# Contracting selector matmuls over the rows that hold data (4 or 8) instead of 128, without the zero fills

**Trace summary.** How to read it: one execution, slowest core, us unless ns; L and a number is a source line. 1 busy time by engine, 2 the same in 40 slices (tenths; PEclk the granted TensorE clock), 3 DMA queues, 4 the chain that set the end, 5 groups by cost and what they waited for, 6 DMA issues and landing times.

```text
span 1621.8 us, 22758 instructions
## 1 busy us (share of the span) xinstructions
PE 1542.8 (95%) x8400; PEld 1340.7 (83%) x8400; DVE 1173.6 (72%) x1247; ACT 917.6 (57%) x887; POOL 78.5 (5%) x90
## 2 busy tenths in 40 slices
PE   7999999999999989998989999999999999999994
PEld 6798978999999989885878788787878878787883
DVE  4666566555445697665468888888988888898887
ACT  4334443434334552232257777877777787777775
POOL 0013100000000000202020000000000000000002
PEclk9989989999999998897979999999999999999997
DMA  8577523797455521434199999999999999999994
GB/s 226 132 117 152 99 68 117 217 298 225 132 146 169 157 87 53 124 105 136 51 352 338 339 395 352 395 388 356 393 352 395 357 394 388 357 393 350 394 341 124
DMA packets 264513, 403.85 MB, mean 249 GB/s; under 512 B 15251, under 2 KB 148671, under 8 KB 264322
## 3 DMA queue, kind: packets, MB, share of 16 engines
q1 hardware_dynamic: 253040, 372.89, 68.1%
q0 software_dynamic: 6208, 22.06, 4.3%
q10 hardware_dynamic: 5202, 8.03, 1.5%
HBM read 372.65 MB, written 30.28 MB: 248 GB/s over the span
## 4 chain that ended last, share of the span: by engine, by line
PE 80%; DVE 9%; issue 4%; ACT 3%; DMA 2%; POOL 1%; SPq 0%; ACTq 0%; DVEq 0%; POOLq 0%
PE bank L470 23%; PE bank L471 23%; PE bank L472 23%; PE bank L646 2%; DVE dense_lo L1558 2%; ACT dense_hi L1172 1%; PE bank L975 1%; PE bank L680 1%; ACT w_hi L1458 1%; PE bank L946 1%; DVE w_lo L2044 1%; PE bank L594 1%; PE bank L556 1%; DVE arena L1896 1%; PE bank L640 1%
## 5 line engine op out<-in xcount | busy, mean ns | idle before, releaser
L2044 DVE TENSOR_TENSOR w_lo<-arena,w_hi 128x2048 fp32r<-128x2048 f32 x268 | 606.4, 2291 | 93.1 <-ACT w_hi L1458 92.9
L1458 ACT ACTIVATE w_hi<-arena 128x2048 fp32r<-128x2048 f32 x268 | 506.5, 1913 | 95.6 <-PE bank L472 85.0
L470 PE MATMUL bank<-w_hi,xg_hi 128*128 128x512 f32 x704 | 278.2, 395 | 1.4 <-DVE xg_lo L2052 1.4
L1558 DVE TENSOR_TENSOR dense_lo<-ring,dense_hi 128x2048 fp32r<-128x2048 f32 (+1 forms) x78 | 169.0, 2166 | 152.4 <-ACT dense_hi L1172 152.4
L472 PE MATMUL bank<-w_hi,xg_lo 128*128 128x512 f32 x704 | 275.2, 391 | 0.0
L471 PE MATMUL bank<-w_lo,xg_hi 128*128 128x512 f32 x704 | 275.0, 391 | 0.0
L1172 ACT ACTIVATE dense_hi<-ring 128x2048 fp32r<-128x2048 f32 (+1 forms) x78 | 140.6, 1802 | 155.5 <-PE bank L472 149.7
L470 PE MATMUL bank<-h_hi,dense_hi 128*128 128x320 f32 x512 | 170.8, 334 | 5.4 <-DVE dense_lo L1558 1.9
L472 PE MATMUL bank<-h_hi,dense_lo 128*128 128x320 f32 x512 | 164.1, 320 | 0.0
L470 PEld LDWEIGHTS bank<-w_hi,xg_hi 128*128 128x128 f32 x704 | 132.8, 189 | 28.3 <-DVE xg_lo L2052 1.7
L472 PEld LDWEIGHTS bank<-w_hi,xg_lo 128*128 128x128 f32 x704 | 132.7, 188 | 28.3
(11 more groups left out here) (391 smaller groups left out, 2377.2 us busy)
## 6 DMA issues: line engine op xcount, KB each, us to landing
arena<-in_w_moe_gate SPq DMA_DIRECT2D x176, 512.0 KB, 10.5
arena<-in_w_moe_up SPq DMA_DIRECT2D x176, 512.0 KB, 11.3
arena<-in_w_moe_down SPq DMA_DIRECT2D x176, 512.0 KB, 10.1
ring<-in_w_in_ab SPq DMA_DIRECT2D x32, 512.0 KB, 8.1
ring<-in_w_in_c SPq DMA_DIRECT2D x32, 512.0 KB, 4.7
expert_rows<-ZERO SPq DMA_DIRECT2D x12, 1024.0 KB, 8.1
ring<-in_w_ffn_gate SPq DMA_DIRECT2D x22, 512.0 KB, 4.1
ring<-in_w_ffn_up SPq DMA_DIRECT2D x22, 512.0 KB, 5.3
```

What stands on the lines that cost most here:

```text
L470: mm(out, left[0], right[0], start=start, stop=False)
L1458: fn(WH[SLOT_OF[p]][:, :], STAGE[:, s, :], ACT.Copy).then_inc(S("unit_hi"), 1)
L1558: v.tensor_tensor(unit_flat(n, DWL), unit_flat(n, DST), unit_flat(n, DWH).bitcast(F32), ALU.subtract).then_inc(S("dense_split"), 1)
L2044: v.tensor_tensor(WL[w][:, :], STAGE[:, s, :], WH[w][:, :].bitcast(F32), ALU.subtract).then_inc(S("unit_split"), 1)
```

**Timings so far.**

| | us |
|---|---|
| time, median of 3 runs | 1625.46 (1623.57 to 1626.21) |
| the profiled execution's own time | 1623.57 |
| its span in the profile | 1621.8 |
| PE busy in the span | 1542.8 (95%) |
| DVE busy | 1173.6 (72%) |
| ACT busy | 917.6 (57%) |
| PE's share of the chain that ended last | 80% |

**Task.**

```python
def _mlstm(q, k, v, i_pre, log_f, C, n, m):
    ...
    def step(carry, inp):
        C, n, m = carry
        qc, kc, vc, ic, fc = inp
        b = jnp.cumsum(fc, axis=-1)
        src = ic - b
        m_t = b + jnp.maximum(m[..., None], lax.cummax(src, axis=2))
        w = jnp.exp(jnp.where(causal, b[..., :, None] + src[..., None, :] - m_t[..., :, None], -jnp.inf))
        w_prev = jnp.exp(b + m[..., None] - m_t)
        s = jnp.einsum('bhtk,bhsk->bhts', qc, kc) * w
        num = jnp.einsum('bhts,bhsv->bhtv', s, vc) + w_prev[..., None] * jnp.einsum('bhtk,bhkv->bhtv', qc, C)
        den = jnp.sum(s, axis=-1) + w_prev * jnp.einsum('bhtk,bhk->bht', qc, n)
        h = num / jnp.maximum(jnp.abs(den), jnp.exp(-m_t))[..., None]
...
def _head_norm(o, g, center):
    if center:
        o = o - jnp.mean(o, axis=-1, keepdims=True)
    o = o * lax.rsqrt(jnp.mean(jnp.square(o), axis=-1, keepdims=True) + EPS)
    return o.reshape(o.shape[0], o.shape[1], -1) * g.astype(jnp.float32)
...
def _trunk(x, positions, ret_s, mc_s, mn_s, mm_s, conv_s, hg_s, p):
    ...
    for l in range(DEPTH):
        j = l // 2
        h = _rmsnorm(x, p['ln_mix'][l])
        if l % 2 == 0:
            mix, r_new, c_new, n_new, m_new, cv_new = _mixer_ab(...)   # retention and mLSTM heads
        else:
            mix, s_new = _mixer_c(...)                                 # HGRN2 heads
        x = x + mix
        h = _rmsnorm(x, p['ln_ffn'][l])
        ffn = _swiglu(...) if l % 2 == 0 else _moe(...)                # top 2 of 8 experts
        x = x + ffn
    y = _rmsnorm(x, p['ln_final'])
```

**Patch.** The selector and the moving operand of the spreading matmuls are cut to the partitions that hold data: 4 for `rows` and `wprow`, 8 for `rsq`. The tiles `rows` and `wprow` get 4 partitions instead of 128. The three memsets and the two waits on `rows_zero` go. Columns, number and order of the matmuls stay.

```diff
--- before.py
+++ after.py
@@ -207,9 +207,9 @@
 
         ident = C("ident")
 
-        def spread_row(u):
-
-            return ident[:, u:u + 1].to_broadcast([P, P])
+        def spread_row(rows, u):
+
+            return ident[0:rows, u:u + 1].to_broadcast([rows, P])
 
         ones = C("ones")
 
@@ -320,10 +320,10 @@
         LBT = small[:, 144:168].rearrange("p (a b) -> p a b", b=8)
         QE = small[:, 168:296].rearrange("p (a b) -> p a b", b=SMP)
         WPS = small[:, 296:424].rearrange("p (a b) -> p a b", b=SMP)
-        rows = sb("rows", [P, 6, NT])
-        I_R, B_R, SRC_R, NGM_R, MT_R, WE_R = [rows[0:H4, i, :] for i in range(6)]
+        rows = sb("rows", [H4, 6, NT])
+        I_R, B_R, SRC_R, NGM_R, MT_R, WE_R = [rows[:, i, :] for i in range(6)]
         Z_R, L_R, T_R = [ROW[0:H4, i, :] for i in range(3)]
-        wprow = sb("wprow", [P, SMP])
+        wprow = sb("wprow", [H4, SMP])
         SPO = sb("SPO", [P, 2, DH])
         ES = C("decay")[:, 0:HG * SMP].rearrange("p (h n) -> p h n", n=SMP)
         NTO = region(24624 + 0, P)[0:36]
@@ -591,7 +591,7 @@
                 pe.wait_ge(S(tag + "_scales"), 1)
                 for u in range(KD):
                     b = open_bank("dve")
-                    ins = mm(b[:, 0:NT], spread_row(u), rsq[:, :], start=True, stop=True)
+                    ins = mm(b[:, 0:NT], spread_row(KD, u), rsq[0:KD, :], start=True, stop=True)
                     close_bank("dve", ins, (tag, "scale", u))
 
 
@@ -704,13 +704,13 @@
 
             def shift(u):
 
-                sel = spread_row(u - H4)
+                sel = spread_row(H4, u - H4)
                 b = open_bank("dve")
-                mm(b[:, 0:NT], sel, rows[:, 3, :], start=True, stop=True)
+                mm(b[:, 0:NT], sel, NGM_R, start=True, stop=True)
                 ins = mm(b[:, NT:NT + SMP], sel, wprow[:, :], start=True, stop=True)
                 close_bank("dve", ins, ("bc", u))
                 b = open_bank("act")
-                ins = mm(b[:, 0:NT], sel, rows[:, 4, :], start=True, stop=True)
+                ins = mm(b[:, 0:NT], sel, MT_R, start=True, stop=True)
                 close_bank("act", ins, ("em", u))
 
             def conv_rows():
@@ -1237,7 +1237,6 @@
 
             def gate_rows():
                 act.wait_ge(S("rows_in"), 32)
-                act.wait_ge(S("rows_zero"), 3)
                 free(fn(I_R, take(("gate", 0))[0:H4, 0:NT], ACT.Identity, bias=gbias[:, 0:1]))
                 free(fn(Z_R, take(("gate", 1))[0:H4, 0:NT], ACT.Identity, bias=gbias[:, 1:2]))
                 act.wait_ge(S("gate_abs"), 1)
@@ -1245,7 +1244,7 @@
                 act.wait_ge(act_step, n)
                 fn(L_R, L_R, ACT.Ln, bias=1.0).then_inc(S("gate_ln"), 1)
                 act.wait_ge(S("gate_exps_in"), 1)
-                fn(wprow[0:H4, :], wprow[0:H4, :], ACT.Exp).then_inc(S("gate_exps"), 1)
+                fn(wprow[:, :], wprow[:, :], ACT.Exp).then_inc(S("gate_exps"), 1)
                 fn(WE_R, WE_R, ACT.Exp).then_inc(S("gate_exps"), 1)
 
             def columns():
@@ -1540,9 +1539,6 @@
                 return bank_of(kind, n)
 
             held = {"kind": "dve"}
-            v.memset(rows[:, :, :], 0.0).then_inc(S("rows_zero"), 1)
-            v.memset(rsq[:, :], 0.0).then_inc(S("rows_zero"), 1)
-            v.memset(wprow[:, :], 0.0).then_inc(S("rows_zero"), 1)
 
             def free(ins):
                 ins.then_inc(emptied[held["kind"]], 1)
@@ -1609,7 +1605,6 @@
                 v.scalar_tensor_tensor(out=T_R, in0=Z_R, scalar=-1.0, in1=Z_R, op0=ALU.mult,
                                        op1=ALU.max).then_inc(S("gate_abs"), 1)
                 dve.wait_ge(S("gate_ln"), 1)
-                dve.wait_ge(S("rows_zero"), 3)
 
                 step(v.scalar_tensor_tensor(out=Z_R, in0=Z_R, scalar=0.0, in1=L_R, op0=ALU.min, op1=ALU.subtract))
                 step(v.tensor_tensor_scan(B_R, C("reset", H4), Z_R, 0.0, ALU.mult, ALU.add))
@@ -1621,7 +1616,7 @@
                 step(v.tensor_tensor(seq(T_R), seq(T_R), m0, ALU.max))
                 step(v.tensor_scalar(NGM_R, T_R, -1.0, None, ALU.mult))
                 v.tensor_tensor(MT_R, B_R, T_R, ALU.add)
-                wp3 = wprow[0:H4, :].rearrange("h (b t) -> h b t", t=TS)
+                wp3 = wprow[:, :].rearrange("h (b t) -> h b t", t=TS)
                 v.tensor_tensor(wp3, seq(NGM_R), m0, ALU.add)
                 v.tensor_tensor(WE_R[:, 0:TP], SRC_R[:, 0:TP], NGM_R[:, TP - 1:TP].to_broadcast([H4, TP]), ALU.add)
                 v.tensor_tensor(seq(WE_R), seq(SRC_R), seq(NGM_R)[:, :, TS - 1:TS].to_broadcast([H4, NB, TS]),
```

**Estimate beforehand.** It took TensorE to bound the stretches the change touches. 1625.5 us plus 0.9 for switches between few rows and 128, minus 0.1 for the start, gave 1626.3 us, with a range from 1622.5 to 1631 us.

**Effect.** Run time went up by 0.59%.

| | before | after |
|---|---|---|
| time, median of 4 runs, us | 1624.51 (1622.44 to 1626.21) | 1634.86 (1634.66 to 1637.61) |
| the profiled execution's own time, us | 1623.57 | 1638.71 |
| its span in the profile, us | 1621.8 | 1636.9 |
| mean granted TensorE clock | 0.959 | 0.952 |
| PE busy, us | 1542.8 | 1557.4 |

The change made the kernel slower: the ratio is 1.0059 with a 95% interval of 1.0032 to 1.0087, or 10.4 us by the medians, whose quotient is 1.0064. Two more executions of the kernel after are on record, outside these four: the profiled one with 1638.71 us, and one with 1628.45 us; the median of all six is 1634.86 us as well. Because the profiled execution was slower than the timed ones, the two spans differ by 15.1 us.

The account below looks back on a forecast made before the run.

Parts of the forecast that it names:

- A spreading matmul costs what its columns cost.: Matmuls of `shift` and `head_scales`: time set by columns, which stay; eight with 320 columns take 4.57 us, 0.57 each.
- Smaller weight loads give nothing.: Spreading matmuls: fewer rows shrink the weight load, but it lies under the preceding matmul's stream, so no gain.
- The zero fills give nothing.: First microseconds: the three memsets and their waits lie where DVE waits for TensorE anyway; no gain.
- Changing between few rows and 128 costs up to 0.15 us each time, half of it taken over 12 changes, 0.9 us in all.: Four shifts and two `head_scales` groups, two switches each: 1.8 us at most, half taken, 0.9 us added.
- The clock stays as it was.: Whole kernel: the sum has no term for a changed granted clock.
- strongest rival: Few-row matmuls lose clock: 3 us in layer 0, 4.6 in layer 1, 0.9 for switches; about 1634 us; slower 0.23.
- The faster rival: Smaller weight loads save 1.6 us over 28 matmuls, clock rises earlier in layer 0, some 2 us; about 1622 us; faster 0.14.

**Why the prediction was wrong.**

The main cause is TensorE's granted clock. While the spreading matmuls contracted over 4 or 8 partitions instead of 128 the chip did not hold or restore the full clock, and they and the full-size matmuls right behind them ran at half speed. The kernel went from 1624.51 to 1634.86 us, ratio 1.0059 (1.0032 to 1.0087). The proof is in trains of 64 such matmuls in a row, in place of the eight that make the head scales: over 128 rows a train took 34.7 us at a clock of 1.00. With nothing changed in that kernel but the rows, it took 68.7 us at 0.50 over 32 rows (layer 0) and 67.2 us at 0.51 over 64 (layer 1), and over 8 rows, in the changed kernel, the same 68.7 and 67.2 us. TensorE (PE) was busy without a break in all of them. A smaller part, about 0.2 us each time, is the price of going between matmuls over few rows and over 128.

Point by point:

- *A spreading matmul costs what its columns cost.* Right at equal clock: the three matmuls of a shift had durations of 0.80, 0.33 and 0.75 us over 4 rows and 0.81, 0.33 and 0.76 over 128, in both cases right behind a change of rows. The Trainium skill, "TensorE: Matmul & The Clock Gate", section "Why this matters for your kernels", says that a single matmul over 32 rows takes the same time as one over 128. The traces agree at equal clock: the shortest records are 427 ns over 8 rows and 429 in the kernel with trains over 32 and 64, beside 432 over 128. The medians of the head scales, 732 beside 433 ns, differ by the clock.
- *Smaller weight loads give nothing.* Right: at the full clock they took 180 ns instead of 185 and lay under the matmuls.
- *The zero fills give nothing.* Right: without them DVE's first copy began at 9.34 us instead of 9.35; it waits for TensorE there.
- *Changing between few rows and 128 costs up to 0.15 us each time, half of it taken over 12 changes, 0.9 us in all.* The price exists and was taken too low: at a clock of 1.00 the second shift with the matmuls next to it took 2.24 us over 4 rows and 1.85 over 128, 0.39 us more for two changes, and the same within 0.02 us in seven traces. The count was too high: the last shift, which follows matmuls over 32 rows, took 2.89 us before and after. By 0.39 us for each of the other five groups (three shifts, two head scales) the term would be 2.0 us. That is an estimate, as in the head scales the fallen clock hides the changes.
- *The clock stays as it was.* This is the step that failed. The sum of 1626.3 us took every duration at the clock of before, the range ended at 1631 us, and the chance of slower was put at only 0.23. The prediction named the lost clock as its strongest rival and priced it at about 1634 us, 3 us in layer 0, 4.6 us in layer 1 and 0.9 us for the changes of rows; that price lay outside its own range. The rival is what happened, and that the measured 1634.86 us is so close to its price is in part luck. With only the head scales cut, the kernel lost 8.3 us (1631.09 beside 1622.83, ratio 1.0038 to 1.0077), near the rival's whole price of 8.5 us. But the shifts, at which the rival lost no clock, cost too (1627.79 with only them cut, ratio 1.0016 to 1.0067), and in layer 1 the eight matmuls lost 3.4 us (7.99 instead of 4.57) and not 4.6, with more lost behind them. The 6 us by which the low clock of layer 0 was to last longer came from no measurement.
- *The faster rival, smaller weight loads that shorten each of 28 matmuls by a tenth, 1.6 us.* It did not happen: 427 ns instead of 432 is one hundredth. Nor is the 1.6 us right as a sum, since four of the 28 have 64 columns and not 320.
- *Why the slower rival was underrated.* In the kernel before, PE was busy in the head scales of layer 0 and of layer 1, and the clock came up in one and stayed up in the other. I took busy time for what keeps the clock and saw no reason for the rows to matter. The Trainium skill, "TensorE: Matmul & The Clock Gate", section "What's actually happening", says that the gate follows how busy the engine has been recently. These runs agree with it over 128 rows and not over fewer: busy in 68.66 of 68.70 us over 8 rows, the engine stood at 0.50.

Where the loss sits: the stretch from the first shift to the head scales of layer 0 grew from 104.4 to 110.1 us, its clock falling from 0.91 to 0.86. With the shifts alone restored to 128 rows it was 102.6 us at 0.91. In all seven traces whose shifts have single matmuls it was 102.6 to 104.4 us at 0.91 or 0.92 with shifts over 128 rows, and 106.9 to 114.7 us at 0.83 to 0.89 with shifts over 4. In the 11 us from the start of the head scales the clock went from 0.72 to 0.57 in layer 0 and from 1.00 to 0.54 in layer 1. The 0.72 is one execution's: in the other three traces with head scales over 128 rows the clock in layer 0 was 1.00, in the other three over fewer rows 0.50. In layer 1 the eight matmuls took 7.99 us instead of 4.57, and the full-size ones after them began 0.27 us apart instead of 0.15 for some microseconds more. A clock that fell is paid for by whatever comes next. Over the whole span the time lost to the clock, estimated as its length times the share of the clock not granted, went from 66.5 to 78.6 us, 12.1 of the 15.1 us by which the profiled executions differ.

What stays open is how the loss divides in any one execution. The clock also falls at other places, at slightly different times in each run: with only the shifts cut, five runs went from 1623.89 to 1634.33 us, one execution of the changed kernel took 1628.45 us, and in the profiled execution of the changed kernel 2.3 of its 15.1 us were lost before the first cut matmul.

**What to carry to other kernels.**

Cutting a matmul's contraction to the rows that hold data saved nothing here at the same clock. It cost about 0.2 us at each change between few rows and 128, and it cost the clock, for itself and for the full matmuls behind it. Zero padding to 128 partitions is cheap where the fills lie in idle time: here three fills of 2.1 us together, in time in which DVE waited anyway, are worth some 10 us. When a change alters the shape of TensorE's work, compare the granted clock of the stretch, not only its busy time; PE was busy at 100% both at 1.00 and at 0.50.

**What the runs showed of the hardware.**

- Trains of 64 fp32 matmuls with 320 columns: over 128 rows clock 1.00, 34.7 us; over 8 and over 32 rows (layer 0) 0.50, 68.7 us each; over 64 rows (layer 1) 0.51, 67.2 us, the same as over 8 rows at that place. So 64 rows did no better than 8; between 64 and 128 nothing was tried.
- Going between matmuls over 4 rows and over 128 cost 0.20 us one way and 0.19 us the other, at a clock of 1.00 and without a wait (2.24 us beside 1.85 for one shift and its neighbours). Coming from 32 rows to 4 cost nothing more.
- The loss in the train is in the clock and not in the matmul: the shortest 8-row record took 427 ns beside 432 over 128 rows, the median of the 8-row train 737 ns.
- The kernel before already has such matmuls in its attention stages, over 32 rows (L680) and over 64 (L642), and a clock of 0.91 there. Whether they are the reason was not tried.
